# Attention values and ones side by side in one 128-column weight tile, squares of six chunks added on VectorE

## The diff under test

One tensor `vall` holds every block of values as three columns of 64: values of one head, ones, values of the other. A slice of 128 columns then gives values and ones (head 0) or ones and values (head 1) as weights of one matmul over the full array, whose output has the numerator in one half of the partitions and the denominator in the other; each head has a PSUM bank of its own. `normalize` reads the halves apart, so its sink addition (or its logarithm) and its final product become two instructions of 64 partitions. In `xnorm` the squares of the first six chunks are added on VectorE and go through one pair of matmuls by ones, those of the last two through another; three norms at the start keep the old form. The weight ring has 8 tiles instead of 9. In the plan the down projection has `prio` 3 instead of 2 while it runs beside the next step, and the first layer's memory projections 2.5 instead of 3.5.

```diff
-NW = 9
+NW = 8
...
+        vall = sb("vall", [128, 30, 3, 64], BF16)
+        vtok, vc, mvc = vall[:, 0:5, 0::2, :], vall[:, 9, 0::2, :], vall[:, 26:30, 0::2, :]
+        vcar = [vall[:, 5 + l, 0::2, :] for l in range(L)]
+        mvb = [vall[:, 10 + 4 * l:14 + 4 * l, 0::2, :] for l in range(L)]
...
         def xnorm(g, l, gj, dst, dkey):
+
             u = V("U")
-            for i in range(4):
-                yield from square_sum(xc(g, 2 * i, 2), xk(g, 2 * i, 2 * i + 1), ones1024[:], "ones1024", u, i == 0, i == 3,
-                                      xk(g, 4, 5) if i == 0 else (), xk(g, 6, 7) if i == 0 else ())
+            if l == 0 and (g == 0 or g == 1 and gj == 0):
+                for i in range(4):
+                    yield from square_sum(xc(g, 2 * i, 2), xk(g, 2 * i, 2 * i + 1), ones1024[:], "ones1024", u, i == 0, i == 3,
+                                          xk(g, 4, 5) if i == 0 else (), xk(g, 6, 7) if i == 0 else ())
+                yield from xscale(g, l, gj, dst, dkey, u)
+                return
+            p = V("sq")
+            for i in range(3):
+                q = p if i == 0 else V("sq")
+                yield Op("act", [(lambda e, i=i, q=q: e.activation(out=sq[q.idx][:], in_=real(xc(g, 2 * i, 2)), func=AF.Square),
+                                xk(g, 2 * i, 2 * i + 1), [("sq", q)], True, 200 + 0.833 * 2 * T, None)],
+                       after=xk(g, 2, 3) if i == 0 else ())
+                if i:
+                    yield o_tt(lambda: sq[p.idx][:], lambda: sq[p.idx][:], lambda q=q: sq[q.idx][:], ALU.add, 2 * T,
+                               [("sq", p), ("sq", q)], [("sq", p)])
+            r = V("sqs")
+            yield o_tt(lambda: sqs[r.idx][:], lambda: sq[p.idx][:, 0, :], lambda: sq[p.idx][:, 1, :], ALU.add, T, [("sq", p)], [("sqs", r)])
+            yield o_pe([mm(ub(u, si, H), ones1024[:], lambda si=si: sqs[r.idx][:, H * si:H * si + H], True, False, [("sqs", r), "ones1024"],
+                           bk(u, si), H, si == 1) for si in range(2)], xk(g, 6, 7))
+            yield from square_sum(xc(g, 6, 2), xk(g, 6, 7), ones1024[:], "ones1024", u, False, True)
+            yield from xscale(g, l, gj, dst, dkey, u)
+
+        def xscale(g, l, gj, dst, dkey, u):
...
             d = V("den")
             dn = lambda: den[d.idx][:, 0:n]
-            src, rk = ub(u, 1, n), bk(u, 1)
+            for h in range(2):
+                p0, p1 = 64 - 64 * h, 128 - 64 * h
+                dh = lambda h=h: den[d.idx][64 * h:64 * h + 64, 0:n]
+                if sink_l is None:
+                    yield o_act(dh, ub(u, h, n, p0, p1), AF.Ln, n, [bk(u, h)], [("den", d, h)])
+                else:
+                    q = n // 4
+                    yield o_tt(lambda dh=dh: dh().rearrange("p (a q) -> p a q", a=4),
+                               lambda h=h, p0=p0, p1=p1: ub(u, h, n, p0, p1)().rearrange("p (a q) -> p a q", a=4),
+                               esink[64 * h:64 * h + 64, 4 * sink_l:4 * sink_l + 4].unsqueeze(2).to_broadcast([64, 4, q]), ALU.add, n,
+                               [bk(u, h), "esink"], [("den", d, h)])
+            dk = [("den", d, 0), ("den", d, 1)]
             if sink_l is not None:
-                q = n // 4
-                yield o_tt(lambda: dn().rearrange("p (a q) -> p a q", a=4), lambda: ub(u, 1, n)().rearrange("p (a q) -> p a q", a=4),
-                           esink[:, 4 * sink_l:4 * sink_l + 4].unsqueeze(2).to_broadcast([128, 4, q]), ALU.add, n,
-                           [bk(u, 1), "esink"], [("den", d)])
-                src, rk = dn, ("den", d)
-            yield o_act(dn, src, AF.Ln, n, [rk], [("den", d)])
-            yield o_act(dn, dn, AF.Exp, n, [("den", d)], [("den", d)], scale=-1.0)
-            yield o_tt(out, lambda: shape(ub(u, 0, n)()), lambda: shape(dn()), ALU.mult, n, [bk(u, 0), ("den", d)], wkeys)
+                yield o_act(dn, dn, AF.Ln, n, dk, dk)
+            yield o_act(dn, dn, AF.Exp, n, dk, dk, scale=-1.0)
+            for h in range(2):
+                yield o_tt(out[64 * h:64 * h + 64], lambda h=h: shape(ub(u, h, n, 64 * h, 64 * h + 64)()),
+                           lambda h=h: shape(den[d.idx][64 * h:64 * h + 64, 0:n]), ALU.mult, n, [bk(u, h), dk[h]], wkeys)
+
+        def vones(i, h):
+
+            return vall[:, i, h:h + 2, :].rearrange("p b n -> p (b n)")
...
-                                  lambda g2: vcar[l][:, 64 * g2:64 * g2 + 64], ("vcar", l), 0))
+                                  lambda g2: vones(5 + l, g2), ("vcar", l), 0))
...
-            subs = []
-            for part in range(2):
-                for ti, (kf_, kkey, vf_, vkey, kd) in enumerate(tiles):
-                    for g2 in range(2):
-                        lhs, lk = (vf_(g2), [vkey]) if part == 0 else (ones1[:], ["ones1"])
-                        subs.append(mm(ub(u, part, 512, 64 * g2, 64 * g2 + 64), lhs, lambda g2=g2, kd=kd: pTb[ps[g2].idx][:, kd, :],
-                                       ti == 0, ti == nt - 1, lk + [("pT", ps[g2])], bk(u, part), 512, ti == nt - 1,
-                                       ((0, 64 * g2), "c"), 216 if g2 == 0 else 14))
-            yield o_pe(subs)
+            yield o_pe([mm(ub(u, g2, 512), vf_(g2), lambda g2=g2, kd=kd: pTb[ps[g2].idx][:, kd, :], ti == 0, ti == nt - 1,
+                           [vkey, "ones1", ("pT", ps[g2])], bk(u, g2), 512, ti == nt - 1)
+                        for g2 in range(2) for ti, (kf_, kkey, vf_, vkey, kd) in enumerate(tiles)])
...
-                        subs.append(mm(ub(u, part, 512, 64 * hj, 64 * hj + 64), lhs, lambda hj=hj, kt=kt: pTb[ps[hj].idx][:, kt, :],
-                                       kt == 0, kt == 1, lk + [("pT", ps[hj])], bk(u, part), 512, kt == 1, ((0, 64 * hj), "c"),
-                                       216 if hj == 0 else 14))
-            yield o_pe(subs, before=[("pb", c)])
+            yield o_pe([mm(ub(u, hj, 512), vones(10 + 4 * l + 2 * kt + c, hj), lambda hj=hj, kt=kt: pTb[ps[hj].idx][:, kt, :],
+                           kt == 0, kt == 1, [("mvb", l), "ones1", ("pT", ps[hj])], bk(u, hj), 512, kt == 1)
+                        for hj in range(2) for kt in range(2)], before=[("pb", c)])
...
-                            subs.append(mm(ub(u, part, 64, 64 * hj, 64 * hj + 64, 64 * c), lhs,
-                                           lambda hj=hj, c=c, kt=kt: pTb[ps[hj].idx][:, 0, 128 * c + 64 * kt:128 * c + 64 * kt + 64],
-                                           kt == 0, kt == 1, lk + [("pT", ps[hj])], bk(u, part), 64, kt == 1, ((0, 64 * hj), "c"),
-                                           40 if hj == 0 else 14))
-            yield o_pe(subs, before=[("pb", 0), ("pb", 1)])
+            yield o_pe([mm(ub(u, hj, 64, c0=64 * c), vones(26 + 2 * kt + c, hj),
+                           lambda hj=hj, c=c, kt=kt: pTb[ps[hj].idx][:, 0, 128 * c + 64 * kt:128 * c + 64 * kt + 64], kt == 0, kt == 1,
+                           ["mvc", "ones1", ("pT", ps[hj])], bk(u, hj), 64, kt == 1)
+                        for hj in range(2) for c in range(2) for kt in range(2)], before=[("pb", 0), ("pb", 1)])
...
-        lead[2:2] = [Stream(s_memn(), 10, 1.8), Stream(s_mem(0), 16, 3.5, U=1)]
+        lead[2:2] = [Stream(s_memn(), 10, 1.8), Stream(s_mem(0), 16, 2.5, U=1)]
...
-            dn.prio = 2
+            dn.prio = 3
```

More of the change, by code:

```diff
@@ L412, in build_program @@
         kh = sb("kh", [128, T], BF16)
-        vtok = sb("vtok", [128, 5, 128], BF16)
+        vall = sb("vall", [128, 30, 3, 64], BF16)
+        vtok, vc, mvc = vall[:, 0:5, 0::2, :], vall[:, 9, 0::2, :], vall[:, 26:30, 0::2, :]
+        vcar = [vall[:, 5 + l, 0::2, :] for l in range(L)]
+        mvb = [vall[:, 10 + 4 * l:14 + 4 * l, 0::2, :] for l in range(L)]
         a_f = sb("a_f", [128, 4, T], F32)
@@ L427, in build_program @@
         kcT = sb("kcTs", [128, 128], BF16)
-        vc = sb("vcs", [128, 128], BF16)
         mkcT = sb("mkcTs", [128, 2, 256], BF16)
-        mvc = sb("mvcs", [128, 2, 256], BF16)
         mkh = [sb("mkh%d" % l, [128, 2, 256], BF16) for l in range(L)]
-        mvb = [sb("mvb%d" % l, [128, 2, 256], BF16) for l in range(L)]
         kcar = [sb("kcar%d" % l, [128, 128], BF16) for l in range(L)]
-        vcar = [sb("vcar%d" % l, [128, 128], BF16) for l in range(L)]
         pcar = [sb("pcar%d" % l, [128, 2, 2], F32) for l in range(L)]
@@ L442, in build_program @@
         bd64 = sb("bd64", [128, 128], BF16)
-        ones1 = sb("ones1", [128, 64], BF16)
         wb = [sb("w%d" % i, [128, 2048], BF16) for i in range(NW)]
@@ L632, in swa_pair @@
                     tiles.append((lambda g2: kcar[l][64 * g2:64 * g2 + 64, :], ("kcar", l),
-                                  lambda g2: vcar[l][:, 64 * g2:64 * g2 + 64], ("vcar", l), 0))
+                                  lambda g2: vones(5 + l, g2), ("vcar", l), 0))
                 else:
                     tiles.append((lambda g2: kh[64 * g2:64 * g2 + 64, qc - 128:qc], "kh",
```

(25 more changed lines are left out.)

## What the kernel has to compute

```python
def layer(x, mem_k, mem_v, cache_k, cache_v, conv_state, ...):
    u = rms_norm(x, attn_norm_g) @ w_in
    q, k, v, cb, cc, cx, mq = jnp.split(u, SPLIT_IDX, axis=-1)
    ...  # q, k: rms_norm per head of 64
    a = window_attention(q, k, v, sinks)   # 8 q heads, 2 kv heads, window 128, chunks of 64
    cy = cb * causal_conv(cc * cx, conv_state, conv_w)
    mo = memory_attention(mq, mem_k, mem_v)   # 4 heads, 256 memory tokens
    mix = concat([rms_norm(a), rms_norm(cy), rms_norm(mo)])
    h = x + mix @ w_out
    gate, up = jnp.split(rms_norm(h, ffn_norm_g) @ w_gate_up, 2, axis=-1)
    return h + (jax.nn.silu(gate) * up) @ w_down
# sink attention: p = exp(s) / (sum(exp(s)) + exp(sink)); o = p @ v
```

## The kernel as it stood

| | before |
|---|---|
| time, median of 3 runs | 3126.24 us (lowest 3124.52) |
| the profiled execution's own time; its span | 3127.66 us; 3126.1 us |
| spans of the 8 cores | 3115.6 to 3126.1 us |
| TensorE busy (PE) | 3071.5 us, 98% |
| VectorE (DVE), ScalarE (ACT) busy | 1315.1 us (42%), 1240.9 us (40%) |
| chain that ended last | PE 95%, DMA 3%, DVE 1%, ACT 1% |
| GpSimd's DMA queue | 378.59 MB, 80.5% of 16 engines |

### Profiler output for the unedited kernel

How to read it: one execution, slowest core, us unless ns; L and a number is a source line. 1 busy time by engine, 2 the same in 40 slices (tenths; PEclk the granted TensorE clock), 3 DMA queues, 4 the chain that set the end, 5 groups by cost and what they waited for, 6 DMA issues and landing times.

```text
span 3126.1 us, 64528 instructions; the slowest of 8 cores (3115.6 to 3126.1 us)
## 1 busy us (share of the span) xinstructions
PE 3071.5 (98%) x25368; PEld 2341.3 (75%) x25368; DVE 1315.1 (42%) x2362; ACT 1240.9 (40%) x1826; POOL 459.1 (15%) x860
## 2 busy tenths in 40 slices
PE   6999999999999999999999999999999999999999
PEld 3677778777787787877768777787877878777767
DVE  5626335263352634525244262543525345253321
ACT  6525344253442524435144351534425354352420
POOL 1111111111111111111111111111111111111111
PEclk9999999999999999999999999999999999999999
DMA  9687969789697896979989798796988969789775
GB/s 191 108 133 126 145 99 142 116 135 142 98 145 115 138 140 101 156 112 176 152 140 152 105 141 127 120 141 97 143 121 128 139 99 145 108 134 135 127 134 109
DMA packets 147910, 407.53 MB, mean 130 GB/s; under 512 B 28960, under 2 KB 41376, under 8 KB 147616
## 3 DMA queue, kind: packets, MB, share of 16 engines
q0 software_dynamic: 127360, 378.59, 80.5%
q1 hardware_dynamic: 20256, 24.82, 2.8%
HBM read 768.73 MB, written 14.20 MB: 250 GB/s over the span
## 4 chain that ended last, share of the span: by engine, by line
PE 95%; DMA 3%; DVE 1%; ACT 1%; issue 1%; SPq 0%; DVEq 0%; ACTq 0%
PE ps L491 90%; PE ps L493 5%; DMA o_mv<-rs 1%; DMA x<-xT 1%; DMA o_mk<-rs 0%; DVE xa L510 0%; DMA yT<-x 0%; DVE mx L510 0%; ACT sq L567 0%; DVE x L506 0%; ACT rs L500 0%; SPq L111 0%; ACT pT L500 0%; DVE sqs L506 0%; DVE rs L510 0%
## 5 line engine op out<-in xcount | busy, mean ns | idle before, releaser
L491 PE MATMUL ps<-mx,w 128*128 128x288 bf16 x13312 | 1650.4, 286 | 4.9 <-DVE mx L510 4.9
L491 PEld LDWEIGHTS ps<-mx,w 128*128 128x128 bf16 x13312 | 1303.5, 98 | 336.7 <-issue 7.5
L500 ACT ACTIVATE rs<-ps 128x576 f32<-128x576 f32 (+1 forms) x550 | 353.8, 646 | 1232.6 <-PE ps L491 1212.5
L491 PE MATMUL ps<-act,w 128*128 128x288 bf16 (+1 forms) x5648 | 738.6, 286 | 0.2 <-ACT pT L500 0.2
L506 DVE TENSOR_TENSOR act<-ps,rs 128x576 bf16<-128x576 f32 x352 | 266.8, 758 | 1041.7 <-PE ps L491 1041.7
L491 PEld LDWEIGHTS ps<-act,w 128*128 128x128 bf16 x5648 | 535.7, 98 | 197.1 <-issue 66.7
L111 POOL DMA_DIRECT2D w<-WA x536 | 284.1, 531 | 1717.5 <-PE ps L491 1684.8
L491 PE MATMUL ps<-xa,w 128*128 128x288 bf16 x3328 | 451.8, 289 | 4.0 <-DVE xa L510 3.0
L491 PEld LDWEIGHTS ps<-xa,w 128*128 128x128 bf16 x3328 | 327.8, 99 | 94.4 <-issue 9.2
L506 DVE TENSOR_TENSOR x<-ps,x 128x288 f32<-128x288 f32 (+1 forms) x384 | 212.6, 554 | 236.1 <-PE ps L491 233.8
L111 POOL DMA_DIRECT2D w<-WD x256 | 135.3, 529 | 919.2 <-PE ps L491 798.7
(11 more groups left out here) (102 smaller groups left out, 1242.8 us busy)
## 6 DMA issues: line engine op xcount, KB each, us to landing
w<-WA POOLq DMA_DIRECT2D x536, 512.0 KB, 9.0
w<-WD POOLq DMA_DIRECT2D x256, 352.0 KB, 5.3
x<-xT SPq DMA_DIRECT2D x16, 576.0 KB, 10.9
yT<-x SPq DMA_DIRECT2D x16, 576.0 KB, 8.8
mkcTs<-mkcT POOLq DMA_DIRECT2D x16, 128.0 KB, 7.1
mvcs<-mvc POOLq DMA_DIRECT2D x16, 128.0 KB, 7.7
x<-memT SPq DMA_DIRECT2D x4, 256.0 KB, 11.2
o_mk<-rs SPq DMA_DIRECT2D x6, 128.0 KB, 10.5
```

Of the source, the lines that this page charges most:

```text
L491: fn = lambda e: e.matmul(real(out), real(lhsT), real(rhs), start=first, stop=last)
L500: fn = lambda e: e.activation(out=real(out), in_=real(in_), func=func, scale=scale, bias=bias)
```

## Timing with the edit

Faster: a run takes 0.84% less time than it did.

The changed kernel took 3099.0 us (median of 5 runs) against 3126.6 us before: a ratio of 0.9916, 95% interval 0.9900 to 0.9932, or 21 to 31 us less. Ratios compare only executions in which no die ran at a lower clock, medians hold all of them, and where slow ones move a median far, only the ratio is given. The profiled execution took 3097.8 us, its span is 3096.2 us.

What follows compares the result with a forecast made beforehand. TensorE, busy for 98% of the span, was taken as the bound. Its queue loses 27 us (15 less some 3, plus 15); a few microseconds of new waits and a few back lead to 3098 us, range 3076 to 3121.

Steps and rivals of the forecast that it cites:

- Full matmuls: Attention matmuls by values and ones: no tiled/full changes, 0.15 us for each of about 100 visits, 15 us less.
- short matmuls: The sample's short matmuls in the attention visits: as full matmuls they give back some 3 us of the 15.
- Norms: Wide norms: 29 of them drop four matmuls by ones each, 116 x 0.126 = 15 us less on TensorE.
- VectorE pays: Norms and attention units: some 200 us more VectorE work, charged as only a few microseconds of new TensorE waits.
- The down projection's place: Plan: down projection keeps more matmuls as fillers; with earlier memory projections filling the start, a few microseconds back.
- The shorter ring: Weight ring, strongest way to a slower time: tiles 4 us late in each of 16 steps cost 64 us: 3163 us.

## Review

### Why the prediction was right in its total, and where its terms were off

**The main cause.** TensorE set the time before (98% busy) and after, and its queue got 34.7 us shorter: 3071.5 to 3036.8 us busy. Idle time grew by 4.8 us, so the span fell by 29.9 us and the time from 3126.6 to 3099.0 us. Put back alone in the changed kernel, the matmuls by values and ones in column tiles cost 24 us (ratio to the kernel before 0.9994 in place of 0.9916) and the old norms 12 us (0.9955). The two do not simply add up: the kernel before with only the new plan (ring of 8, both new places) had a ratio of 1.0061, and onto that the new norms brought 21 us (0.9994) and the full matmuls 33 us (0.9955). The gain stays only because the down projection was moved back in the plan: with that one place put back the changed kernel took as long as the kernel before (0.9984, 0.9941 to 1.0027), and so it did with both places put back (1.0012).

**Full matmuls: right in kind, too small.** The prediction saw that the columns stay the same and that the change between tiled and full matmuls goes, and put it at 0.15 us for about 100 visits less 3 us that short matmuls would give back: 12 us. A visit is a run of these matmuls between full ones. Measured from start to start, with six full matmuls ahead, a lone visit fell from 1.82 to 1.60 us, 0.22 less, and one with the sample's 64-column matmuls by 0.24: they give nothing back. Some 95 visits make 20 us. The 0.15 came from two bounds, 0.126 us for a full matmul of 288 columns and 0.224 us for one of 512; they start 0.123 and 0.215 us apart. With these, the prediction's own rows give 0.25 us: 1.33 us up to the first tiled matmul less ten at 0.123, and 1.87 us of tiled ones less eight at 0.215. The Trainium skill, page "TensorEngine Tiling (Array Packing)", section "Key Properties", says that changing the tiling mode drains TensorE and gives no price; the trace agrees, with 0.22 us for a visit as the price here.

Of the rest of the 24 us, some 3 belong to the plan: in its order one visit of the tiled matmuls in most steps took 2.01 us in place of 1.82. Why is not shown.

**Norms: right.** 116 matmuls fewer were put at 15 us; they gave 15.6 us of TensorE and 12 us of time, while TensorE's waits for weights went from 4.0 us with the old norms to 9.1 us with the new.

**VectorE pays: right that it need not show, wrong about why.** VectorE was put at some 200 us more and took 166. The prediction charged a few microseconds of waits since TensorE had other streams to run, and TensorE's waits for VectorE did grow by only 3.6 us. But the other work is the down projection of the step before, and there is only so much: 352 matmuls a step, some 43 us at 0.123 us each. In the changed kernel with that projection at its old place, the attention's output was ready for scaling 56.2 us after its first scores instead of 45.4 us before the change. The down projection ran out, TensorE waited 23.6 us for the scaled output in all (4.9 us before), and in 50 us around one such wait the granted clock was 0.93 where the changed kernel had 1.00. The Trainium skill, page "TensorE: Matmul & The Clock Gate", "Part 1: The HAM clock gate", says that the array falls back to half rate when it idles; the trace agrees: just behind waits of 1.85 us and less the clock was 0.50, the lower of its levels of 1.2 and 2.4 GHz.

**The down projection's place: the step that failed.** The prediction counted it, with the earlier memory projections, as a few microseconds back. It is the condition of the gain: put back alone it cost the changed kernel 21 us (0.9984 against 0.9916), and both places together 30 us (1.0012). On the kernel before, the new places with the ring of 8 tiles lost 19 us (1.0061): there the slowest core had 13.2 us of waits for weights, against none, and was busy for 8.7 us more. The changed kernel has 9.1 us of those waits left. That the total came out near the forecast is partly luck. TensorE's queue got 34.7 us shorter instead of 27, and TensorE's idle time, put at a few microseconds more and a few back, grew by 4.8 us.

**The shorter ring: the way to a slower time did not happen.** The prediction named late weight tiles, up to 64 us, as the strongest way to a slower time. Eight tiles in place of nine, alone on the kernel before, gave a ratio of 0.9987 (0.9951 to 1.0024) and at most 1.0 us of waits for weights. With the two new places in the plan as well, they were 13.2 us. Whether nine tiles would remove them there was not tried.

**What stays open.** At the old place the changed kernel's attention chain is 10.8 us longer than before the change (56.2 against 45.4 us). With the new place it takes 48.8 us, so 7.4 of the 10.8 go with the plan alone; the other 3.4 were not split between the half-width VectorE instructions, the new norms and the order of TensorE's queue.

### What to carry to other kernels

Where TensorE is the bound, price a change of tiling mode from timeline starts across a whole lone visit, from the full matmuls before it to those behind it, and count visits rather than columns. When a change buys TensorE time with a longer chain on another engine, look at how much filler is left when that chain ends: the same change was worth 26 us or nothing that shows, depending on one number in the order of the streams. A plan is tuned to its kernel: test its settings on the old and the new kernel before crediting either.

### What the runs showed of the hardware that I had not expected

Short full matmuls did not cost more than short tiled pairs: in the visit with the sample, eight full matmuls of 64 columns took the place of sixteen tiled ones, and the visit got 0.24 us shorter, as much as the one without them (0.22). The prediction had them give 3 us back.

As the prediction's 200 us assumed, VectorE's instructions over 64 partitions take as long as those over 128. After the change and before it, by form:

```profile
L504 DVE TENSOR_TENSOR den<-ps,esink 64x512 f32<-64x512 f32 x128 | 88.1, 688 | 20.7 <-PE ps L489 17.2
```

```profile
L506 DVE TENSOR_TENSOR den<-ps,esink 128x512 f32<-128x512 f32 x64 | 44.2, 690 | 76.9 <-PE ps L493 76.8
```

Splitting this instruction by partitions doubled its cost, from 44.2 to 88.1 us.
